# Chunked delta rule on eight cores: two heads on one stationary operand in the triangular inverse, and its loads in other pieces

**Profiler page.** How to read it: one execution, slowest core, us unless ns; L and a number is a source line. 1 busy time by engine, 2 the same in 40 slices (tenths; PEclk the granted TensorE clock), 3 DMA queues, 4 the chain that set the end, 5 groups by cost and what they waited for, 6 DMA issues and landing times.

```text
span 836.4 us, 9863 instructions; the slowest of 8 cores (814.5 to 836.4 us)
## 1 busy us (share of the span) xinstructions
PE 771.2 (92%) x3611; PEld 571.8 (68%) x3611; DVE 665.6 (80%) x1051; ACT 454.8 (54%) x710; POOL 42.8 (5%) x34
## 2 busy tenths in 40 slices
PE   7799999999899979799999899999999989998866
PEld 2567678874599944586666676667888866666654
DVE  1899897789645644579999989999999878878766
ACT  4353247443543311762556855448788767676564
POOL 0000000311422200000000000000000000000000
PEclk9999999999999989799999999999999999999989
DMA  8980546967523679957999875557999999999991
GB/s 262 309 260 1 151 146 194 321 159 237 149 73 125 179 247 327 342 197 228 340 359 338 266 277 205 193 188 243 326 331 331 330 301 335 333 326 312 285 335 54
DMA packets 66580, 207.39 MB, mean 248 GB/s; under 512 B 15842, under 2 KB 37090, under 8 KB 48996
## 3 DMA queue, kind: packets, MB, share of 16 engines
q1 hardware_dynamic: 66532, 206.76, 76.1%
HBM read 204.64 MB, written 2.10 MB: 247 GB/s over the span
## 4 chain that ended last, share of the span: by engine, by line
PE 48%; DVE 24%; DMA 23%; ACT 2%; issue 1%; SPq 1%; DVEq 0%; ACTq 0%
DMA raw<-in_v 14%; PE ps L640 10%; PE ps L641 9%; PE ps L642 9%; PE ps L694 8%; DVE hot L1938 4%; DVE low_part L1821 4%; PE ps L1041 4%; DMA wq<-in_w_q 3%; DVE kv L1529 3%; DMA w_up<-in_w_up 2%; DVE hot L1944 2%; PE ps L636 2%; PE ps L1056 1%; DVE solve L1689 1%
## 5 line engine op out<-in xcount | busy, mean ns | idle before, releaser
L1821 DVE TENSOR_TENSOR low_part<-raw,high_part 128x1024 fp32r<-128x1024 f32 x218 | 257.7, 1220 | 39.0 <-ACT high_part L1388 37.9
L1388 ACT ACTIVATE high_part<-raw 128x1024 fp32r<-128x1024 f32 x218 | 222.1, 1059 | 63.8 <-DMA raw<-in_v 53.4
L640 PE MATMUL ps<-high_part,wthl 128*128 128x512 f32 x256 | 104.5, 408 | 17.8 <-DVE low_part L1821 17.6
L641 PE MATMUL ps<-low_part,wthl 128*128 128x512 f32 x256 | 101.0, 395 | 0.0
L642 PE MATMUL ps<-high_part,wthl 128*128 128x512 f32 x256 | 100.6, 393 | 0.0
L640 PE MATMUL ps<-high_part,h2hi 128*128 128x512 f32 x180 | 79.3, 441 | 3.5 <-DVE low_part L1821 3.3
L640 PEld LDWEIGHTS ps<-high_part,wthl 128*128 128x128 f32 x256 | 48.5, 189 | 41.5 <-DVE low_part L1821 19.4
L1041 PE MATMUL ps<-raw,h2T 128*128 128x512 f32 x152 | 71.4, 592 | 0.0
L642 PE MATMUL ps<-high_part,h2lo 128*128 128x512 f32 x180 | 70.7, 393 | 0.0
L641 PE MATMUL ps<-low_part,h2hi 128*128 128x512 f32 x180 | 70.5, 392 | 0.0
L1395 ACT ACTIVATE actg<-ps 128x512 f32<-128x512 f32 x32 | 35.6, 1114 | 49.7 <-PE ps L1041 40.8
(11 more groups left out here) (318 smaller groups left out, 1305.3 us busy)
## 6 DMA issues: line engine op xcount, KB each, us to landing
raw<-in_u SPq DMA_DIRECT2D x64, 1024.0 KB, 7.7
raw<-in_v SPq DMA_DIRECT2D x64, 1024.0 KB, 26.1
XH<-in_adaT SPq DMA_DIRECT2D x32, 512.0 KB, 8.0
ada<-in_adaT SPq DMA_DIRECT2D x8, 1024.0 KB, 16.5
wg<-in_w_own SPq DMA_DIRECT2D x4, 2048.0 KB, 16.7
wq<-in_w_q SPq DMA_DIRECT2D x2, 4096.0 KB, 32.0
XH<-in_xT SPq DMA_DIRECT2D x2, 2048.0 KB, 16.5
wraw<-in_w_kv SPq DMA_DIRECT2D x4, 1024.0 KB, 16.3
```

The source lines that it names most:

```text
L640: pe.matmul(o, wh, xh, start=start, stop=False)
L641: pe.matmul(o, wh, xl, start=False, stop=False)
L1388: act.activation(high_of(n).rearrange("p a n -> p (a n)"), raw_of(n).rearrange("p a n -> p (a n)"), ACT.Copy).then_inc(part_high, 1)
L1821: dve.tensor_tensor(low_of(i), raw_of(i), high_of(i).bitcast(F32), ALU.subtract).then_inc(low_dve, 1)
```

**Old kernel.**

| what | value |
|---|---|
| time, median of 3 runs (lowest to highest) | 830.66 us (830.58 to 831.45) |
| the profiled execution's own time | 838.17 us |
| its span on the profiled core (slowest of 8; others 814.5 to 831.3) | 836.4 us |
| busy: TensorE, weight load, VectorE, ScalarE, GpSimd | 771.2, 571.8, 665.6, 454.8, 42.8 us |
| HBM read and written | 204.64 and 2.10 MB, 247 GB/s over the span |
| chain that ended last | PE 48%, DVE 24%, DMA 23%, ACT 2% |
| of it `w_up<-in_w_up`, `wq<-in_w_q` | 2%, 3% |

**Task.**

```python
g = jnp.cumsum(g, axis=-1)
gam = jnp.exp(jnp.where(incl, g[..., :, None] - g[..., None, :], -jnp.inf))
kb = kc * bt[..., None]
lower = jnp.where(strict, jnp.einsum('nbhid,nbhjd->nbhij', kb, kc) * gam, 0.0)
t_inv = lax.linalg.triangular_solve(eye + lower, jnp.broadcast_to(eye, lower.shape),
                                    left_side=True, lower=True, unit_diagonal=True)
u = jnp.einsum('nbhij,nbhje->nbhie', t_inv, vc * bt[..., None])
w = jnp.einsum('nbhij,nbhjd->nbhid', t_inv, kb * jnp.exp(g)[..., None])
...
def step(state, inp):
    q_d, k_d, u_c, w_c, a_c, gl = inp
    v_new = u_c - jnp.einsum('bhcd,bhde->bhce', w_c, state)
    o = jnp.einsum('bhcd,bhde->bhce', q_d, state) + jnp.einsum('bhij,bhje->bhie', a_c, v_new)
    state = state * jnp.exp(gl)[..., None, None] + jnp.einsum('bhcd,bhce->bhde', k_d, v_new)
    return state, o
...
y_dn = o_dn.reshape(B_, S_, DN_V_W) @ w_dn_up[l]
y_sw = o_sw @ w_swa_up[l]
merged = jax.nn.sigmoid(g_dn) * y_dn + jax.nn.sigmoid(g_sw) * y_sw
x = x + gate1 * (merged @ w_out[l])
...
x = x + gate2 * peer_ffn(h2, ...)   # scores, top-k, then u and v of 16384 experts
```

**Patch.** Two heads (a pair) share each product of the merging levels. In the first level `L` of two heads is one stationary operand (the tile is now stored so that the even and the odd 32-blocks of columns of the four heads lie together, `split_order`), and the moving operand is the odd blocks of `XT`. The plain inverse is gathered for the even blocks alone, with both heads' blocks in one operand (`X_first`), and `t1` is written into the half of its rows that fits, the rest being zero. In the second level ScalarE first copies the first halves of `L` of two heads together (`firsts`), and the transposes of `XT` of two heads are taken together (`X_half`). Each level thus has two products for a tile where it had four, twice. The decay rows and the gram matrix are written to PSUM in the split order, with the mask copied once into it. Diagonal blocks leave tile by tile. `w_up` is two tiles with a load each, the attention's half first. A modulation block stands ahead of `swa_norm` and another in the first batch, where two stood ahead of it.

```diff
--- before.py
+++ after.py
@@ -203,9 +203,27 @@
         L = [L_all[:, H * t:H * t + H] for t in range(TILES)]
         gm = L
         XT_all = at("XT_all", [P, TILES * H, P], O + 32)
-        X_all = at("X_all", [P, TILES * H, P], O + 72)
         XT = [XT_all[:, H * t:H * t + H] for t in range(TILES)]
-        X = [X_all[:, H * t:H * t + H] for t in range(TILES)]
+        X_first = at("X_first", [P, TILES * H // 2, P], O + 72)
+        t1_all = at("t1", [P, 3, H // 2, 2, 2 * BLOCK], O + 80)
+        firsts = at("firsts", [P, 3, H // 2, P], O + 83)
+        X_half = at("X_half", [P, 3, H // 2, P], O + 96)
+        t1 = [t1_all[:, w] for w in range(3)]
+        neg_split = at("neg_split", [P, 2 * H, 2 * BLOCK], O + 94)
+        def split_order(x):
+            return x.rearrange("p h n -> p (h n)").rearrange("p (b h n) -> p b h n", b=2, h=H)
+        def split_columns(x, b):
+            return x.rearrange("p h (a b n) -> p h a b n", a=2, b=2)[:, :, :, b]
         solve = at("solve", [P, BLOCK, BLOCK], O + 64)
         blocks = at("blocks", [P, BLOCK, BLOCK], O + 68)
         solveT = at("solveT", [P, BLOCK, BLOCK], O + 68)
@@ -220,7 +238,7 @@
         def work(name, kb):
             return [at(f"{name}{w}", [P, H, P], O + kb + 2 * w) for w in range(3)]
-        vb, kbe, t1 = [work(n, kb) for n, kb in (("vb", 48), ("kbe", 54), ("t1", 96))]
+        vb, kbe = [work(n, kb) for n, kb in (("vb", 48), ("kbe", 54))]
         def kept(name, kb):
             return [at(f"{name}{t}", [P, H, P], O + kb + 2 * t) for t in range(TILES)]
@@ -234,7 +252,7 @@
         probT = at("probT", [P, QH, 2, P], O + 120)
-        w_up = at("w_up", [P, 2, 4, D], O + 160.125)
+        w_up = [at("w_up0", [P, 4, D], O + 176.125), at("w_up1", [P, 4, D], O + 160.125)]
         wo = at("wo", [P, DC, D], O + 128)
         diag = [at("diag0", [P, DC, P], O + 64), at("diag1", [P, DC, P], O + 88)]
         gate1row = XH[:, 0:2, 256:768]
@@ -332,8 +350,8 @@
             "gate_dve", "gate_act", "gcum_mm", "gt_copied", "kt_mm", "kt_copied", "lnk_ready", "e_ready", "exps_ready")]
         vt_mm, vb_done, diag_ready, er_mm, gram_mm, gm_done, gam_done, L_done, solve_moved, invT_in, inv_in, solve_done = [sem(n) for n in (
             "vt_mm", "vb_done", "diag_ready", "er_mm", "gram_mm", "gm_done", "gam_done", "L_done", "solve_moved", "invT_in", "inv_in", "solve_done")]
-        lv_s, lv_t1, lv_p, lv_x, kb_ready, fin_mm, u_copied = [sem(n) for n in (
-            "lv_s", "lv_t1", "lv_p", "lv_x", "kb_ready", "fin_mm", "u_copied")]
+        lv_s, lv_t1, firsts_done, lv_p, lv_x, kb_ready, fin_mm, u_copied = [sem(n) for n in (
+            "lv_s", "lv_t1", "firsts_done", "lv_p", "lv_x", "kb_ready", "fin_mm", "u_copied")]
         scan_w, vn_done, scan_k, S_done = [sem(n) for n in ("scan_w", "vn_done", "scan_k", "S_done")]
         sw_mm, sw_masked, sw_max, sw_exp, sw_norm, pt_mm, pt_copied, pv_mm, osw_done = [sem(n) for n in (
             "sw_mm", "sw_masked", "sw_max", "sw_exp", "sw_norm", "pt_mm", "pt_copied", "pv_mm", "osw_done")]
@@ -492,11 +510,13 @@
             own(3, wz, 10, 4)
             own(4, wg[0], 14, 4)
             own(5, wg[1], 18, 4)
-            sp.wait_ge(L_done, TILES)
-            for b in range(BLOCKS):
-                sp.dma_start(d_blocks[:, b].rearrange("a i j -> i a j"),
-                             diagonal(L_all, b)).then_inc(solve_moved, 16)
-            sp.wait_ge(solve_moved, 64)
+            for t in range(TILES):
+                sp.wait_ge(L_done, t + 1)
+                for b in range(BLOCKS):
+                    rows, first = slice(BLOCK * b, BLOCK * (b + 1)), BLOCK * (b // 2)
+                    sp.dma_start(d_blocks[H * t:H * (t + 1), b].rearrange("h i j -> i h j"),
+                                 split_order(L[t])[rows, b % 2, :, first:first + BLOCK]).then_inc(solve_moved, 16)
+            sp.wait_ge(solve_moved, 512)
             sp.dma_start(blocks[:].rearrange("p i j -> p (i j)"), d_blocks.rearrange("a b i j -> (a b) (i j)")).then_inc(solve_moved, 16)
             sp.wait_ge(own_mm, 4)
             own(6, wg[2], 22, 4)
@@ -508,20 +528,28 @@
             sp.dma_start(d_solveT.rearrange("a b i j -> (a b) (i j)"), solveT[:].rearrange("p i j -> p (i j)")).then_inc(solve_moved, 16)
             sp.dma_start(d_solve.rearrange("a b i j -> (a b) (i j)"), solve[:].rearrange("p i j -> p (i j)")).then_inc(solve_moved, 16)
             sp.wait_ge(zeros, 3)
-            sp.wait_ge(solve_moved, 112)
-            for d_x, x, x_in_place in ((d_solveT, XT_all, invT_in), (d_solve, X_all, inv_in)):
-                for b in range(BLOCKS):
-                    sp.dma_start(diagonal(x, b), d_x[:, b].rearrange("a i j -> i a j")).then_inc(x_in_place, 16)
+            sp.wait_ge(solve_moved, 560)
+            for b in range(BLOCKS):
+                sp.dma_start(diagonal(XT_all, b), d_solveT[:, b].rearrange("a i j -> i a j")).then_inc(invT_in, 16)
+            for second in range(2):
+                for b in (0, 2):
+                    rows = 2 * BLOCK * second + BLOCK * (b // 2)
+                    sp.dma_start(X_first[rows:rows + BLOCK, :, BLOCK * b:BLOCK * (b + 1)],
+                                 d_solve[second:TILES * H:2, b].rearrange("a i j -> i a j")).then_inc(inv_in, 16)
             late_pair(8)
             late_pair(9)
             sp.wait_ge(own_mm, 10)
             sp.dma_start(ogain, a["p_ogain"]).then_inc(late_in, 16)
-            for p in range(10, 14):
-                late_pair(p)
-            sp.wait_ge(vt_mm, TILES)
+            late_pair(10)
+            late_pair(11)
+            w_up_parts = a["w_up"].rearrange("(s k p) n -> p s k n", s=2, p=P)
             sp.wait_ge(gram_mm, TILES)
             sp.wait_ge(kq_mm, 1)
-            sp.dma_start(w_up[:], a["w_up"].rearrange("(s k p) n -> p s k n", s=2, p=P)).then_inc(up_in, 16)
+            sp.dma_start(w_up[1][:], w_up_parts[:, 1]).then_inc(up_in, 16)
+            late_pair(12)
+            late_pair(13)
+            sp.wait_ge(vt_mm, TILES)
+            sp.dma_start(w_up[0][:], w_up_parts[:, 0]).then_inc(late_in, 16)
             late_pair(14)
             late_pair(15)
             sp.wait_ge(gmo_done, 1)
@@ -604,7 +632,8 @@
                     pool.wait_ge(conv_done, 2 * KV)
                 pool.tensor_tensor(gm[t], over_h(ident), over_n(ecol, t), ALU.mult).then_inc(diag_ready, 1)
             pool.wait_ge(own_mm, 5)
-            pool.memset(X_all[:], 0.0).then_inc(zeros, 1)
+            pool.memset(t1_all[:], 0.0)
+            pool.memset(X_first[:], 0.0).then_inc(zeros, 1)
             pool.wait_ge(own_mm, 7)
             pool.memset(XT_all[:], 0.0).then_inc(zeros, 1)
@@ -742,12 +771,17 @@
                 else:
                     pe.wait_ge(kt_copied, TILES)
                 pe.wait_ge(diag_ready, t + 1)
-                mul(ps[:, 2 + t % 2, :], ones, flat(gm[t])).then_inc(er_mm, 1)
+                for b in range(2):
+                    mm = mul(ps[:, 2 + t % 2, 256 * b:256 * b + 256].rearrange("p (h a n) -> p h a n", h=H, a=2), ones, split_columns(gm[t], b))
+                mm.then_inc(er_mm, 1)
             def gram(t):
                 tok = slice(t * P, (t + 1) * P)
                 pe.wait_ge(L_done, t) if t else pe.wait_ge(kt_copied, TILES)
-                each_head(4, lambda h, o: mul(o, kv[:, h, tok], kv[:, h, tok])).then_inc(gram_mm, 1)
+                by_block = ps[:, 4, :].rearrange("p (b h a n) -> p h a b n", b=2, h=H, a=2)
+                for h in range(H):
+                    mm = mul(by_block[:, h], kv[:, h, tok], kv[:, h, tok].rearrange("p (a b n) -> p a b n", a=2, b=2))
+                mm.then_inc(gram_mm, 1)
             def rows_and_gram(t):
                 if t + 2 < TILES:
@@ -883,6 +917,15 @@
             pe.wait_ge(own_copied, 9)
+            def each_pair(bank, f):
+                for p in range(2):
+                    m = f(p, ps[:, bank, p * P:(p + 1) * P])
+                return m
+            def own_columns(w, p):
+                return t1[w][:, p].rearrange("p h n -> p (h n)")
             between = {
                 0: [lambda: swa_turn(0), lambda: swa_turn(1), swa_values, own_gram, None],
                 3: [lambda: scan_kv(0), lambda: scan_wS(1), lambda: scan_kv(1), lambda: scan_wS(2), lambda: scan_kv(2)],
@@ -896,22 +939,29 @@
                         value_rows(t, 2 * w + 1)
                 pe.wait_ge(invT_in, 64)
                 for w, t in enumerate(tiles):
-                    each_head(2 * w, lambda h, o: mul(o, L[t][:, h], XT[t][:, h])).then_inc(lv_s, 1)
+                    each_pair(2 * w, lambda p, o: mul(o.rearrange("p (h a n) -> p h a n", h=2, a=2), flat(L[t])[:, p * P:(p + 1) * P],
+                                                      split_columns(XT[t][:, 2 * p:2 * p + 2], 1))).then_inc(lv_s, 1)
                 fill[0]()
                 pe.wait_ge(inv_in, 64)
                 for w, t in enumerate(tiles):
                     pe.wait_ge(vb_done, t + 1)
```

(66 more changed lines are left out.)

**Forecast.** The prediction took the chain through the block exchange, TensorE's busy batches and the up-projection weight load as the bound: 1 + 3 + 10.5 + 5.5 = 20 us off 830.7 gives 811 us, range 803 to 821 us.

**After the run.** Change in run time: -1.4%.

The changed kernel takes 819.5 us (median; 830.6 before), a ratio of 0.9863 with a 95% interval of 0.9828 to 0.9899: 11 us, where 20 were forecast. One of the four executions is left out of the ratio: it took 884.0 us, with the cores of one die at a granted clock of 0.82 to 0.83. The profiled execution took 818.87 us, its slowest core 817.1 us.

A forecast was written before the change was run, and what follows sets the result against it.

The forecast's parts named there:

- TensorE's products: In the three merging batches, halving four sets of products in each of eight tiles frees 14.2 us; 10 to 11 us counted on.
- waits for VectorE: In the batches, TensorE's saved time may partly become waits for VectorE, which comes close to TensorE's new time in the last.
- The up-projection weight: Between the batches' end and the next loads, 19.7 us; loading the half needed first early saves 5 to 6 us.
- the front: Exchange of the diagonal blocks through DRAM before the batches: 1 us saved on the way out and 3 us coming back.
- sending the diagonal blocks out tile by tile: After the last tile, 3.70 us went on sending blocks out; seven tiles now leave earlier, saving 1 us.
- bringing back half as many rows: At the second gather, waited for 8.30 us, half as many rows return for the untransposed inverse, saving 3 us.
- the ways to be wrong: Slower case, 834 us, chance of slower 0.04: VectorE and narrow ScalarE copies set the pace, late up-weight half, mask copies delay.
- the forecast let the gain pass whole: From the moment the output and query weights may load, 308.6 us, what is saved before is saved at the end.

**Why the forecast had the direction right and the gain almost twice too large.**

The forecast was 811 us, within 803 to 821; measured were 819.5 us, inside the range but near its end. 11 us were gained of the 20 forecast.

**Main cause of the gain: TensorE's products.** In three batches of merging TensorE was the busy engine, and 64 of its products were taken away. The batches went from 21.6, 23.7 and 16.4 us to 17.9, 19.4 and 14.9 us, 9.4 us together. With each merge product issued twice and all else as changed they were 22.0, 23.7 and 16.4 us again, and the ratio to the kernel before rose from 0.9863 to 0.9952 (0.9936 to 0.9969).

**The size of that term** was forecast as 10 to 11 of 14.2 us; it was 9.4. Of the 14.2, 1.3 us (three tiles' first products) fell ahead of the first merge, where TensorE waits anyway. Of the rest batch 1 gave 3.7 of 4.0, batch 2 4.3 of 5.3, batch 3 1.4 of 3.6. Most of what is missing in the last two went to waits for VectorE, as the forecast warned: with nine late modulation blocks cut to 32 columns, batch 2 took 18.5 us and batch 3 a median of 13.7 (13.1 at best). In batch 3 VectorE was already busy 12.7 of 14.9 us. Another 0.3 to 0.9 us of its shortfall stays unexplained.

**The up-projection weight** was forecast at 5 to 6 us; it was 4.3. The stretch from the last scan product of batch 3 to the load of the output weight went from 16.6 to 12.4 us. With the weight in two loads, the half needed first issued early, and nothing else of the change, it was 12.4 us too; with one load again in the otherwise changed kernel it was 17.8 us. The stretch was shorter than the forecast took it to be: it counted 19.7 us from a cut 1 us ahead of it to the load of the query weight 1 us behind it, where the slowest core had 17.6 us and the median 16.6. The path was right, but not all of the gain is waiting for the load. That wait was 0.8 to 2.6 us. After it TensorE ran at a lower clock for a while: 67 records took 13.2 us at a mean granted clock of 0.80 (medians), against 10.9 us at 1.00 in the changed kernel. So 2.3 of the 4.3 us came back through the clock, which the forecast had no term for, and 1.9 us are idle time, most of it the wait. Whether the earlier load or the new order of the steps did it was not separated. That the 4.3 us alone reach the end is not shown: the two loads in the kernel before gave a ratio of 1.0042 (0.9921 to 1.0163).

**The step that failed is the front.** The forecast gave 1 us for sending the diagonal blocks out tile by tile and 3 us for bringing back half as many rows. Measured, the first turn of attention's probabilities came 1.4 us later than before (0.5 us of it stood already at the end of the last conv). That is 5.4 us of the 8.5 us between forecast and result, and three things are in it:

- The 8.30 us wait for the gather was read as the price of the gather. It is a piece of the chain on the slowest core, where TensorE idled 0.99 us for it. Such a piece ended last, but other work ran beside it and ended little earlier, so it is not time that nothing else covers. On the other seven, and after the change on all, TensorE waits at that moment for the softmax: masked scores, maximum, exponentials and scaling, 12.05 us on VectorE and ScalarE in both kernels, which starts only after the solution. On those seven the gather landed 0.9 to 3.1 us before the softmax was done. Fewer rows could not shorten that.
- Tile by tile means 32 transfers instead of 4, at 0.43 us of SyncE's time for each and up to 2.2 us for some. When the last triangle was ready 5 to 12 were still to be issued, by core, and the blocks' solution began 10.1 us after it instead of 9.5. With 14 of the 32 on ScalarE's queue it was 8.85 us on every core, which is then VectorE's own work ahead of it. So sending tile by tile was worth 0.7 us at most. Four issues of 0.43 us would fit between two triangles (2.0 to 2.65 us apart), so the transfers left over come from the long issues; what made these long is not shown.
- The copies of the mask into the split order (VectorE, ahead of the first mask) held the triangles up by 0.9 us, which the forecast named only among the ways to be wrong. With the copies made earlier that 0.9 us was back, but the ratio did not move (0.9865): SyncE was still issuing, and the solution began no earlier.

Two modulation blocks fewer ahead of the softmax took 4.0 us of VectorE's work out (1.98 us each where they stood), of which 1.0 showed: VectorE then waited 2.9 us for the solution to land in DRAM.

The Trainium skill (DMA: Bandwidth & Descriptors, "Issuing engines are not separate DMA queues") says that issuing from several engines only saves the time to initiate the transfers, "which is usually small relative to the DMA itself". For one transfer the second half holds here too, 0.43 us against 1.56 us for the last one, but not for ten in a row, which took 4.7 us on core 1. The first half agrees: what the second queue removed is that time.

**From the load of the output weight on** the forecast let the gain pass whole. The load began 13.0 us earlier and the time fell by 11.1 us; where the other 2 us went stays open.

**What to carry to other kernels.**

Before a transfer's wait is booked as a gain, look at what else ends at the same moment, on every core: here the gather ended 2.1 us after a softmax on two other engines on the slowest core, and on the other seven the softmax was the bound. Splitting a transfer so that it can leave earlier costs the issuing engine time for each piece (0.43 us here, up to 2.2 us for some); multiply it by the pieces that are left after the last input. A wait that idles TensorE can cost more than its length: look at the granted clock of the stretch behind it. And when the busiest engine loses work, count the next engine's load in each stage before taking the whole saving, and move up the loads that the stage's end waits for.

**What was not expected of the hardware.**

- A transfer of 128 runs of 128 bytes cost SyncE 0.43 us to issue (median), some of them 1.2 to 2.2 us, while the last one landed 1.56 us after its issue. The first, issued behind two loads of 2 MB, landed after 12.2 us.
- After 4.2 us without a product TensorE's granted clock was 0.50 (1.2 GHz) in the next 1.76 us, and eight records of transposes took 1.76 instead of 0.87 us. In the kernel before it was 0.50 to 0.53 there on six of eight cores, after 2.4 to 2.9 us without a product. In the changed kernel batch 1 then ran at a mean of 0.89 on core 1 and took 19.2 us; on core 5, at 0.97, it took 17.7 us. So the wait for the softmax costs more than its length. The Trainium skill (TensorE: Matmul & The Clock Gate, "Part 1: The HAM clock gate (the "warmup" mystery)") gives 1.2 GHz for an idle array and 2.4 GHz for a busy one; the 0.50 of this trace agrees.
- Strided operands cost TensorE nothing visible: the merge products on operands made of runs of 32 took the 0.11 us for a record of those on whole heads (1.34 us for twelve).
